# Blocks of the experts' inner columns of 1024, 1024, 1024 and 512 in place of 512 and three of 1024

**Profiler page.** One profiled execution on the slowest core, in us unless ns is written; L12 is line 12 of the kernel. 1 busy time (PEld: TensorE's weight loads), 2 busy tenths in 40 slices (PEclk: granted clock), 3 DMA queues, 4 the chain that ended last, 5 costly groups with the idle time before them and its releaser, 6 DMA issues.

```text
span 2110.4 us, 24689 instructions
## 1 busy us (share of the span) xinstructions
PE 1888.4 (89%) x9635; PEld 1196.0 (57%) x9636; DVE 896.2 (42%) x1178; ACT 626.2 (30%) x1004; POOL 147.4 (7%) x123
## 2 busy tenths in 40 slices
PE   5999999999999999999998789988799877777876
PEld 3855478878888787855983256642278422222222
DVE  3256643456778435476553055630088300000002
ACT  3325432342222224443441045520167200000001
POOL 0006700000000000035000000000000000000000
PEclk9999999999999999999999999999999999999998
DMA  8633012326666332410537977759999799999996
GB/s 322 237 143 97 1 57 64 120 80 195 201 203 219 120 103 62 151 40 1 176 144 299 409 280 249 258 180 382 405 361 372 282 409 405 410 405 410 405 410 259
DMA packets 196720, 492.02 MB, mean 233 GB/s; under 512 B 9058, under 2 KB 85256, under 8 KB 190472
## 3 DMA queue, kind: packets, MB, share of 16 engines
q1 hardware_dynamic: 195120, 490.24, 63.3%
q10 hardware_dynamic: 1496, 0.31, 0.1%
HBM read 489.48 MB, written 1.05 MB: 232 GB/s over the span
## 4 chain that ended last, share of the span: by engine, by line
PE 64%; DMA 25%; DVE 4%; ACT 2%; issue 2%; POOL 1%; SPq 0%; DVEq 0%; ACTq 0%
DMA ring<-in_moe_w 24%; PE ps L1169 8%; PE ps L1188 5%; PE ps L1060 5%; PE ps L1038 4%; PE ps L1042 4%; PE ps L1041 4%; PE ps L1218 4%; PE ps L960 2%; PE ps L957 2%; PE ps L961 2%; PE ps L1229 2%; PE ps L906 2%; PE ps L920 2%; PE ps L931 2%
## 5 line engine op out<-in xcount | busy, mean ns | idle before, releaser
L1188 PE MATMUL ps<-ring,R_mem 128*64 128x512 f32 (+3 forms) x2048 | 353.4, 505 | 81.6 <-DMA ring<-in_moe_w 73.8
L1188 PEld LDWEIGHTS ps<-ring,R_mem 128*64 128x64 f32 (+1 forms) x2048 | 113.1, 131 | 306.3 <-DMA ring<-in_moe_w 157.1
L2124 DVE TENSOR_TENSOR e_parts<-ring,e_parts 128x2048 fp32r<-128x2048 f32 x84 | 192.5, 2297 | 82.6 <-ACT e_parts L1578 82.3
L1229 PE MATMUL ps<-ring 128*64 128x512 f32 (+1 forms) x896 | 178.9, 552 | 47.3 <-DMA ring<-in_moe_w 42.0
L2142 DVE TENSOR_TENSOR R_mem<-R_mem,ps 128x512 f32<-128x512 f32 (+2 forms) x28 | 16.4, 587 | 471.2 <-PE ps L1188 471.2
L1578 ACT ACTIVATE e_parts<-ring 128x2048 fp32r<-128x2048 f32 x84 | 160.6, 1916 | 115.3 <-PE ps L1188 52.0
L626 POOL TENSOR_SCALAR arena<-arena,rinv 128x512 f32<-128x512 f32 (+1 forms) x96 | 128.1, 1349 | 859.4 <-DVE rinv L1925 858.2
L1169 PE MATMUL ps<-e_parts,he_parts 128*128 128x512 f32 x672 | 167.8, 405 | 11.5 <-issue 7.0
L1169 PEld LDWEIGHTS ps<-e_parts,he_parts 128*128 128x128 f32 x672 | 127.3, 193 | 47.6 <-issue 14.8
L1229 PEld LDWEIGHTS ps<-ring 128*64 128x64 f32 (+1 forms) x896 | 46.9, 129 | 171.5 <-DMA ring<-in_moe_w 89.4
L1038 PE MATMUL ps<-hT_hi,ffw_hi 128*128 128x512 f32 x352 | 138.3, 393 | 3.3 <-DVE hT_lo L2007 3.3
(11 more groups left out here) (307 smaller groups left out, 2951.4 us busy)
## 6 DMA issues: line engine op xcount, KB each, us to landing
ring<-in_moe_w SPq DMA_DIRECT2D x336, 1024.0 KB, 13.2
ring<-in_w_ada SPq DMA_DIRECT2D x48, 1024.0 KB, 7.0
ring<-in_w_in SPq DMA_DIRECT2D x22, 1024.0 KB, 6.2
ring<-in_dense_w SPq DMA_DIRECT2D x44, 512.0 KB, 5.2
ring<-in_dense_w SPq DMA_DIRECT2D x11, 1024.0 KB, 4.9
ring<-in_w_out SPq DMA_DIRECT2D x8, 1024.0 KB, 6.3
ring<-in_w_o_mla SPq DMA_DIRECT2D x8, 512.0 KB, 6.4
ring<-in_w_o_gqa SPq DMA_DIRECT2D x8, 512.0 KB, 7.2
```

What stands on the lines that cost most here:

```text
L1188: mm = pe.matmul(ps[v.width * c:v.width * c + v.width, v.up_t[m] + half, at:at + wide], hTe[:, k, v.at:v.at + v.width], w[:, kk * cols + c ...
L1229: mm = pe.matmul(ps[v.width * cc:v.width * cc + v.width, v.y_t_bank, 0:n], gT_t(i)[:, v.width * c:v.width * c + v.width], w[:, at + cc * n ...
L2124: dve.tensor_tensor(e_parts[:, j % 3, 1, :], ring[x_slot(j)][:, 0:2048], e_parts[:, j % 3, 0, :], ALU.subtract).then_inc(sem("x_lo"), 1)
```

**Old kernel.**

| | before |
|---|---|
| median of 3 runs | 2109.84 us (2108.17 to 2111.37) |
| the profiled execution's own time | 2112.19 us |
| its span | 2110.4 us |
| TensorE (PE) busy | 1888.4 us, 89% |
| VectorE (DVE) busy | 896.2 us, 42% |
| ScalarE (ACT) busy | 626.2 us, 30% |
| chain that ended last | PE 64%, DMA 25% (24% are the experts' weights) |

**Computes.**

```python
D_MODEL, SEQ, N_EXPERTS, TOP_K, FFN_EXPERT = 1024, 256, 8, 2, 3584

def swiglu(h, w1, w3, w2):
    return (jax.nn.silu(h @ w1) * (h @ w3)) @ w2

def moe_swiglu(h, router, w1, w3, w2):
    logits = (h @ router).astype(jnp.float32)
    top_val, top_idx = lax.top_k(logits, TOP_K)
    top_w = jax.nn.softmax(top_val, axis=-1)
    combine = jnp.sum(jax.nn.one_hot(top_idx, N_EXPERTS, dtype=jnp.float32) * top_w[..., None],
                      axis=-2).astype(h.dtype)
    y = jnp.zeros_like(h)
    for e in range(N_EXPERTS):
        y = y + combine[..., e:e + 1] * swiglu(h, w1[e], w3[e], w2[e])
    return y
```

**Modification.** The block of 512 columns comes last in place of first. The last block then has two slabs each of w1, w3 and w2, and the first has four. Since only two slabs follow the last slab of the third block's w2, the steps that ScalarE and VectorE took at the third slab behind it are placed at the second.

```diff
-XS = (512, 1024, 1024, 1024)
-XS_AT = (0, 512, 1536, 2560)
+XS = (1024, 1024, 1024, 512)
+XS_AT = (0, 1024, 2048, 3072)
...
-                        elif j == (XLAST[s, "w3"] if s < LAST_S else XLAST[s - 1, "w2"]) + 3:
+                        elif j == (XLAST[s, "w3"] + 3 if s < LAST_S else XLAST[s - 1, "w2"] + 2):
                             if not v.shared:
                                 turned_back()
...
-                    if v.p and j == XLAST[LAST_S - 1, "w2"] + 3:
+                    if v.p and j == XLAST[LAST_S - 1, "w2"] + 2:
                         turned_lo(LAST_S)
```

**Estimate beforehand.** It took weight transfers to bound the six 64-row experts and TensorE the two split-operand experts. Waits +9.5, slow matmuls +1, last turn -3.8, faster matmuls and shorter gate product -1 gave about +5.5 us: 2115.3 us, range 2109.5 to 2120.

**Effect.** Run time went up by 0.55%.

| | before | after |
|---|---|---|
| median (runs) | 2110.22 us (5) | 2121.67 us (5; 2118.93 to 2125.68) |
| the profiled execution's own time | 2112.19 us | 2121.67 us |
| its span | 2110.4 us | 2119.9 us |
| PE busy | 1888.4 us | 1889.7 us |
| ACT busy | 626.2 us | 626.0 us |

The ratio is 1.0055, with a 95% interval of 1.0044 to 1.0065: the change costs 9 to 14 us. No engine has more work than before, so the time is in waits or in slower matmuls. The mean granted clock of TensorE doesn't show it: over the whole span it was 0.982 before and 0.986 after.

A forecast was written before the change was run, and what follows sets the result against it.

The forecast's parts named there:

- slower by over 0.2%: Whole kernel: the change makes it slower by over 0.2%, chance 0.64; within 0.2% had 0.26, faster by over 0.2% 0.10.
- Two new waits of some 4.8 us, 9.5 us in all: Last block's first w3 slab, both split-operand experts: TensorE waits about 4.8 us each for block 2's turned columns' split.
- A wait there costs its length, as the ring is full: 128-row expert and expert with 128 rows plus 32-row tail: TensorE-bound, so each TensorE wait adds its full length.
- After such a pause TensorE may run slow; 1 us added: Behind the new waits: matmuls may run slow for a little, as 6 did behind the pause at 1394; 1 us added.
- 3.8 us given back at the last turn, and 1 us of faster matmuls and a shorter gate product: Last turn: waits shrink by 1.5 and 2.3 us; full-clock matmuls and a shorter gate product may give 1 us more.
- In the 64-row experts the shorter turn vanishes behind the transfers: Six experts with the 64-row tail alone: bound by weight transfers, so the shorter turn gains nothing in the sum.
- The way to the other side: the ring takes up the new waits, 2103.5 us: New waits absorbed; last-turn gains and 0.4 us in each of six experts remain: 2103.5 us. Faster by over 0.2%: 0.10.

**Why the prediction was wrong.**

The prediction was 2115.3 us with a range of 2109.5 to 2120.0, and slower by over 0.2% as the likeliest case. The kernel took 2121.67 us: the direction and the mechanism of the waits held, the size was half of what was measured, and the time fell outside the range. (The terms of its sum, +9.5 +1 -3.8 -1, make 5.7 us; it wrote about 5.5.)

The main cause of the measured outcome is a new wait of TensorE in each of the two experts that work on split operands. The last block's first w3 slab must wait until the third block's turned columns are split, since both use the same PSUM bank, and with two w1 slabs in place of four no work stands between the turn and that wait. The waits are 4.65 and 4.53 us, and behind them TensorE's granted clock is at half (1.2 GHz) for a few microseconds. With that w3 product in a free bank and its wait dropped, and nothing else changed, the kernel took 2107.48 us, 14.2 us less than the change and 3.1 us less than the kernel before. With the wait made in the old block order alone, by a later turn, it took 2125.73 us, 15.2 us more than before.

- *Two new waits of some 4.8 us, 9.5 us in all.* Right: 9.2 us in the trace, and the timeline shows the chain that was named (ScalarE's slab split, VectorE's, then the columns' split).
- *A wait there costs its length, as the ring is full.* Right, nearly: behind the pause the DMA share was 0.00 for 3.8 us, so the transfers gained nothing from it, and by the medians the delay of 9.2 us cost 8.2 us.
- *After such a pause TensorE may run slow; 1 us added.* This is the step that failed. The granted clock fell from 1.00 to 0.50. The 24 matmuls behind the wait took 8.33 us, and 5.73 us where matmuls with dropped results filled the pause; in the other expert 12 took 4.61 us against 3.02 us. That is 2.6 + 1.6 = 4.2 us in one execution, and by the medians with and without the filling matmuls (2121.67 and 2115.65 us) 6.0 us. The prediction had the evidence in hand, 6 matmuls of 2.92 us behind one pause of the kernel before. These alone lost 1.25 us; it added 1 us for both waits together, and didn't ask how many matmuls come at half clock.
- *3.8 us given back at the last turn, and 1 us of faster matmuls and a shorter gate product.* Nearly right in the trace: the gaps shrank by 1.4 and 2.5 us, and 0.3 us came from the first matmuls behind. Alone, in the old block order, the earlier steps of ScalarE and VectorE gave 5.9 us (2104.65 us); in the new order, with the new waits taken away, the same steps and the shorter turn left 3.1 us (2107.48 us), where the prediction had 4.8 us. So the new order has a cost of its own of about 3 us that the prediction didn't see.
- *In the 64-row experts the shorter turn vanishes behind the transfers.* Right for the three that follow one another (108.1 us each between the copies of their results, before and after). Of the three that start with a full ring two are longer in the new order. From the first matmul to the copy of its result the first expert took 100.4, 100.0 and 100.8 us in three kernels of the old order and 101.5, 101.2 and 100.9 us in three of the new. The interval that holds the one behind the 128-row expert was 112.0, 111.5 and 111.3 us, and 113.2, 112.6 and 112.4 us. For the one behind the expert with the tail it wasn't longer: 111.7, 112.4 and 111.7 us, and 109.9, 110.5 and 112.5 us.
- *The way to the other side: the ring takes up the new waits, 2103.5 us.* It didn't: nothing was moved for 3.8 us behind the wait, and the two kernels with the wait, in either block order, were 11 and 15 us slower than the one before.

Where the new order's own 3 us lie stays open. A possible reason, argued and not tested, is in the transfers of the 64-row experts. Three of the four 512-column slabs of a 64-row expert (the rows of 128x256) and the w2 slabs behind them, in the timeline of TensorE after the change:

```profile
2078.88 1.95 PE L1188 MATMUL ps<-ring,R_mem 128*64 128x256 f32 x16
2081.59 1.95 PE L1188 MATMUL ps<-ring,R_mem 128*64 128x256 f32 x16 [0.76 <-DMA ring<-in_moe_w]
2084.31 1.95 PE L1188 MATMUL ps<-ring,R_mem 128*64 128x256 f32 x16 [0.77 <-DMA ring<-in_moe_w]
2086.96 1.94 PE L1229 MATMUL ps<-ring 128*64 128x512 f32 x8 [0.70 <-DMA ring<-in_moe_w]
2089.43 1.94 PE L1229 MATMUL ps<-ring 128*64 128x512 f32 x8 [0.53 <-DMA ring<-in_moe_w]
2091.99 1.94 PE L1229 MATMUL ps<-ring 128*64 128x512 f32 x8 [0.62 <-DMA ring<-in_moe_w]
```

The slabs of 512 columns come 2.7 us apart, the others 2.56 us. In the old order such slabs lie at the head of an expert, where in three of the experts a full ring already holds them; in the new one they come where each transfer is waited for. Four times 0.15 us in three experts is an estimate of 1.8 us. Two of the three intervals above bear it out, by about 1 us each, and the third doesn't.

By the medians the change is then 8.2 us of delay (2115.65 with the pauses filled, against 2107.48 without the waits), 6.0 us of half clock, and 3.1 us given back in all: 11.1 us over the 2110.55 us of the kernel before. By the trace of one execution each the named parts are 9.2 + 4.2 - 4.2 = 9.2 us. From the experts' first matmul (1118.09 before, 1116.66 after) to the end of the span the two executions differ by 10.9 us, so 1.7 us have no name.

The granted clock was 1.00 ahead of the new wait of the 128-row expert and 0.50 behind it. The Trainium skill, "TensorE: Matmul & The Clock Gate", section "HAM oscillation — how this bites in real kernels", tells of a kernel whose matmuls start cold again, at the lower clock, after each wait for data. The trace agrees at the two new waits. It doesn't show it at every wait: behind the pause of 2.47 us at the last turn of the 128-row expert, 48 matmuls took 11.17 us in the kernel before, at a granted clock of 1.00.

**What to carry to other kernels.**

When a block is made smaller, look for every wait that the block's own work used to cover: here two slabs of w1 covered a split chain of 5.6 us (1612.44 to 1618.08) with about 0.7 us to spare, by an estimate from the rate of its matmuls. Price a new pause of TensorE with the slow matmuls behind it, each time it occurs, and take their number and length from a pause in the trace at hand. Look also at which waits come only from a shared PSUM bank: here the smaller block left a bank free, and moving one product there took the wait away.

**What the runs showed of the hardware.**

- The cost of half clock behind the same wait isn't fixed. In the 128-row expert it was 2.6 us (24 matmuls in 8.33 us) after the change and 1.6 us (48 in 12.64 us) with the wait made in the old order; in the expert with the tail it was 1.6 us (12 in 4.61 us) and 2.5 us (12 in 5.49 us). At the last turn a pause of 2.47 us was followed by 48 matmuls in 11.17 us in the kernel before, and in 12.57 us with the late turn.
- Eighteen matmuls with dropped results, 4.36 us of work in each of two pauses, made the kernel 6.0 us faster than idling did (medians of 7 and 5 runs).
- Where each transfer was waited for, matmuls on 1 MB slabs with 512 columns for each row started 2.7 us apart and those on slabs with 1024 columns 2.56 us apart, at a DMA share of 1.04 and 1.03.
